# Where ScalarE rounds the weight chunks during block two's three-map heads

## The diff under test

In steps 0 to 4 of the attention, ScalarE takes its roundings from a new list with three places a step: ahead of the exponentials, between the first two copies and the third, and behind the third copy. Before, all stood at the second place, and each step rounded what the next step's units would need. Position 16 goes ahead of the exponentials of step 1, and position 17 behind its third copy. Position 19 goes ahead of the exponentials of step 3; position 20 moves from step 4 to the end of step 3. Positions 15 and 18 stay. What is computed is the same.

```diff
--- before.py
+++ after.py
@@ -283,6 +283,7 @@
     return [hd for j, hd in enumerate(HEADS_TWO) if len(hd.maps) == 3 and j + lag(HEADS_TWO, j) == i]
 
 
+Z2_ROUNDED = ((None, 15, None), (16, None, 17), (None, 18, None), (19, None, 20), (None, None, None))
 AFTER_F2, AFTER_DN = ("f1", "z2 0"), ("z2 1", "final")
 
 
@@ -1416,15 +1417,17 @@
 
             def attention(heads, tile, tt, between, after):
                 for i in range(len(heads) + STEPS_AFTER):
+                    between(i, 0)
                     if i < len(heads):
                         exps(heads[i], tile)
                     due = [hd for j, hd in enumerate(heads) if j + lag(heads, j) == i]
                     early = [hd for hd in due if len(hd.maps) == 3]
                     for hd in early:
                         copies(hd, tile, tt, (0, 1))
-                    between(i)
+                    between(i, 1)
                     for hd in due:
                         copies(hd, tile, tt, (2,) if hd in early else (0, 1, 2))
+                    between(i, 2)
                     after(i)
 
             def copy_row(c):
@@ -1535,7 +1538,7 @@
                         mix_high(0)
                         round_chunk("o", 1)
 
-                attention(HEADS_ONE, tile1, turned1, lambda i: None, after)
+                attention(HEADS_ONE, tile1, turned1, lambda i, place: None, after)
                 round_chunk("o", 2)
                 take_squares("f2", (0, 1))
                 round_chunk("o", 3)
@@ -1581,8 +1584,15 @@
                         copy_out(p)
                 round_to("z2", BEFORE_HEADS + 3)
 
-                def between(i):
-                    for p, half in Z2_BETWEEN[i + 1] if i + 1 < len(Z2_BETWEEN) else ():
+                def between(i, place):
+
+
+                    if i < len(Z2_ROUNDED):
+                        p = Z2_ROUNDED[i][place]
+                        if p is not None:
+                            round_to("z2", p + 2)
+                        return
+                    for p, half in Z2_BETWEEN[i + 1] if place == 1 and i + 1 < len(Z2_BETWEEN) else ():
                         if half == 0:
                             round_to("z2", p + 2)
```

## The computation

```python
h = rmsnorm(x, norm_mix)
proj = h @ w_in                      # 1024 x 7680: q, k, v of 24 heads, and three gates
q, k, v = heads(proj[..., :MIX_WIDTH]), ...
gates = sigmoid(proj[..., 3 * MIX_WIDTH:])
o_a = dilated_mixture(q[:, a_sl], k[:, a_sl], v[:, a_sl])   # 4 outputs of 3 heads each
o_b = moba_attention(...)                                   # 6 heads
o_c = stick_breaking_attention(...)                         # 6 heads
...
x = x + merged @ w_o
return x + square(relu(rmsnorm(x, norm_mlp) @ w_up)) @ w_down
```

## The kernel as it stood

| what | us |
|---|---|
| median of 3 runs (lowest to highest) | 1917.17 (1911.7 to 1919.98) |
| profiled execution: time, span | 1920.41, 1918.6 |
| PE busy in the span | 1857.8 (97%) |
| POOL busy | 1437.8 (75%) |
| ACT busy | 988.4 (52%) |
| DVE busy | 913.4 (48%) |
| steps of the three-map heads in the first layer, 1115 to 1190: PE busy | 71.15 of 75.00 |
| the same stretch: POOL, ACT, DVE busy | 43.64, 38.73, 36.03 |
| first mark of the stretch: exponentials of the first head | 1126.33 |

### Its profile

One profiled execution on the slowest core, in us unless ns is written; L12 is line 12 of the kernel. 1 busy time (PEld: TensorE's weight loads), 2 busy tenths in 40 slices (PEclk: granted clock), 3 DMA queues, 4 the chain that ended last, 5 costly groups with the idle time before them and its releaser, 6 DMA issues.

```text
span 1918.6 us, 37038 instructions
## 1 busy us (share of the span) xinstructions
PE 1857.8 (97%) x15544; PEld 1804.0 (94%) x15544; DVE 913.4 (48%) x1817; ACT 988.4 (52%) x1531; POOL 1437.8 (75%) x660
## 2 busy tenths in 40 slices
PE   6999998999999999889999999999999999999999
PEld 3999997999999998879999998999999999999999
DVE  3675597475148478854121634343311634343321
ACT  2544466544454445664445445575554444575543
POOL 1888872788878887548888965588898964588896
PEclk9999999999999999999999999999999999999999
DMA  9999752695689886436645643365664643455662
GB/s 315 360 348 302 258 182 82 224 366 182 193 301 367 301 296 187 132 132 221 195 156 183 215 153 116 131 194 176 198 198 159 216 154 111 132 189 179 193 210 88
DMA packets 357077, 397.94 MB, mean 207 GB/s; under 512 B 9016, under 2 KB 319024, under 8 KB 356912
## 3 DMA queue, kind: packets, MB, share of 16 engines
q1 hardware_dynamic: 356752, 395.38, 62.8%
q10 hardware_dynamic: 160, 0.20, 0.1%
HBM read 394.51 MB, written 1.05 MB: 206 GB/s over the span
## 4 chain that ended last, share of the span: by engine, by line
PE 86%; DVE 4%; SPq 3%; ACT 3%; DMA 2%; POOL 2%; issue 1%; ACTq 0%; DVEq 0%
PE bank L729 77%; POOL w_lo L695 2%; PE bank L1006 1%; PE bank L964 1%; SPq L590 1%; PE bank L760 1%; PE bank L764 1%; PE bank L761 1%; SPq L557 1%; ACT arena L1396 1%; SPq L554 1%; SPq L600 1%; PE bank L720 1%; DMA arena<-in_ada_w 1%; DMA ring<-in_ffn_w_in 1%
## 5 line engine op out<-in xcount | busy, mean ns | idle before, releaser
L695 POOL TENSOR_TENSOR w_lo<-ring,w_hi 128x1024 fp32r<-128x1024 f32 (+2 forms) x656 | 1437.6, 2218 | 465.9 <-ACT w_hi L1258 465.5
L1258 ACT ACTIVATE w_hi<-ring 128x1024 fp32r<-128x1024 f32 (+2 forms) x656 | 628.9, 983 | 401.7 <-PE bank L729 377.6
L729 PE MATMUL bank<-hn,w_hi 128*128 128x256 f32 x2752 | 772.0, 281 | 9.4 <-ACT arena L1575 4.9
L729 PE MATMUL bank<-hn,w_lo 128*128 128x256 f32 x2752 | 764.8, 278 | 0.0
L729 PE MATMUL bank<-hn_lo,w_hi 128*128 128x256 f32 x2752 | 764.7, 278 | 0.0
L729 PEld LDWEIGHTS bank<-hn,w_hi 128*128 128x128 f32 x2752 | 518.7, 188 | 14.7 <-ACT arena L1575 6.5
L729 PEld LDWEIGHTS bank<-hn,w_lo 128*128 128x128 f32 x2752 | 519.3, 189 | 0.0
L729 PEld LDWEIGHTS bank<-hn_lo,w_hi 128*128 128x128 f32 x2752 | 517.5, 188 | 0.9 <-issue 0.5
L729 PE MATMUL bank<-gated,w_hi 128*128 128x256 f32 x1408 | 244.4, 279 | 1.2 <-POOL w_lo L695 1.2
L729 PEld LDWEIGHTS bank<-gated,w_hi 128*128 128x128 f32 x1408 | 213.7, 188 | 1.4 <-POOL w_lo L695 1.4
L729 PE MATMUL bank<-gated,w_lo 128*128 128x256 f32 x704 | 196.1, 279 | 0.0
(11 more groups left out here) (237 smaller groups left out, 2433.4 us busy)
## 6 DMA issues: line engine op xcount, KB each, us to landing
ring<-in_ffn_w_in SPq DMA_DIRECT2D x88, 1024.0 KB, 7.4
ring<-in_w_in SPq DMA_DIRECT2D x72, 1024.0 KB, 5.2
arena<-in_ada_w SPq DMA_DIRECT2D x35, 2048.0 KB, 10.9
ring<-in_w_up SPq DMA_DIRECT2D x32, 1024.0 KB, 5.5
ring<-in_w_down SPq DMA_DIRECT2D x32, 1024.0 KB, 5.2
ring<-in_ffn_w_out SPq DMA_DIRECT2D x32, 768.0 KB, 5.4
ring<-in_ffn_w_out SPq DMA_DIRECT2D x32, 640.0 KB, 4.1
ring<-in_w_in SPq DMA_DIRECT2D x16, 512.0 KB, 3.7
```

What stands on the lines that cost most here:

```text
L695: pool.tensor_tensor(w_lo[:, q, ks], ring[:, r, k0:k0 + n], w_hi[:, q, ks], ALU.subtract) \
L729: last = mm(out, a, b, start=start and i == 0, stop=stop and i == 2)
L1258: f(w_hi[:, q, half * 4:half * 4 + n], ring[:, r, k0:k0 + n], ACT.Copy).then_inc(weights_rounded, 1)
```

## Forecast, written ahead of the run

The prediction took TensorE to bound the kernel. Waits of 2.0 and 1.5 us, less 1.0 us given back, made 2.5 us a layer, 5 us slower in all: 1922 us, range 1913 to 1930.

## On the chip

Change in run time: +0.42%.

The kernel after the change takes 1924.42 us (median of 15 runs, 1921.57 to 1936.34), the kernel before 1916.51 us (median of 15, 1911.70 to 1923.48 and one run of 4361.88). The ratio is 1.0042 with a 95% interval of 1.0024 to 1.0060: 8 us slower.

The account below looks back on a forecast made before the run.

Parts of the forecast that it names:

- TensorE bounds the stretch, and at most 3.85 us a layer can be won: Around block two's three-map heads, TensorE was busy 71.15 of 75.00 us, so the change could return at most 3.85 us a layer.
- The copy-out at position 16 hardly moves: ScalarE's copy-out, for which TensorE waited 1.81 us, still has two roundings ahead of it; little of that wait comes back.
- The first head's scalings meet a GpSimd run of four halves: VectorE's scalings, held by GpSimd's run lengthened by two halves of 2.37 us, end near 1140.3; TensorE waits 2.0 us.
- The same with chunk 21 (position 19) at the fourth head: A like collision of scalings and GpSimd's run, estimated at 1.5 us, partly from two roundings (1.95 us) before the copy-out.
- Earlier halves give back 1.0 us: GpSimd's halves, coming earlier, were to return perhaps 1.0 us a layer.
- The other side: VectorE slips scalings between GpSimd's halves; TensorE loses nothing, regains two thirds of its waits, 2.5 us a layer: 1912 us.

## Afterwards

### Why the prediction was right in direction and range, and too small in size

The prediction was 1922 us, within 1913 to 1930, 5 us slower; the measurement is 1924.42 us, 8 us slower.

"The stretch" is one layer's time from the start of the first head's exponentials to the start of the eighth's; it took 70.46 us before and 74.74 us after. The main cause of the outcome is that ScalarE's new rounding times place GpSimd's subtractions on top of VectorE's scalings, which are then held back until GpSimd's run ends, and that TensorE waits for both these and two copy-outs: its waits in one layer rose from 3.9 to 8.1 us. With the scalings in a form that GpSimd does not hold back, the same change cost 1.31 us a layer instead of 4.28, and only 0.3 us of it was idle time of TensorE.

- *TensorE bounds the stretch, and at most 3.85 us a layer can be won.* Right as a bound for this change: TensorE's busy time was 66.61 us before and 66.67 after. As a limit it was slightly low. With the scalings freed and the copy-outs ahead of the late roundings, the stretch went from 70.46 to 66.52 us, 3.94 us less, with 0.7 us of waits left, as TensorE's busy time was also 0.7 us shorter.
- *The copy-out at position 16 hardly moves, because two roundings still stand ahead of it, so its 1.81 us wait does not come back.* Right in the wait, 1.89 us after, but not for the whole reason. With two roundings fewer ahead of it, it should have started earlier. With the scalings freed it began 18.2 us after the first exponentials, against 18.1 us before, because the third copy ahead of it then waited 1.95 us for TensorE. After the change it began at 20.8 us: the second head's exponentials started 4.3 us later, as the maxima that they need stand behind the held scalings on VectorE, and TensorE came 2.75 us later as well.
- *The first head's scalings meet a GpSimd run of four halves, and TensorE waits 2.0 us for them.* Right, to the size: 1.97 us. They were forecast to end 14.0 us after the first exponentials began, and ended 14.04 us after.
- *The same with chunk 21 (position 19) at the fourth head, 1.5 us, partly because the copy-out there gets two roundings put in front of it.* This step failed, and it is the larger part of the miss. The run that chunk 21 lengthened held the third head's scalings for 7.05 us, and TensorE did not wait for them at all; nor did it when only positions 16 and 19 were moved. What cost time was position 20, rounded late. It stands directly ahead of the copy-out of position 17, whose wait rose from 0.65 to 2.54 us, and its own GpSimd run of 4.72 us held the fourth head's scalings, whose wait rose from 0.8 to 1.2. That is 2.3 us where 1.5 were priced: two waits in a row, and not one.
- *Earlier halves give back 1.0 us.* Mis-sized: the only wait that went was 0.4 us for a low part of the weights. So a layer's waits rose by 2.0 and 2.3 us, and by 0.35 for the turned maps' copies and the first copy-out, less 0.4: 4.2 us, not 2.5. That the forecast lay no further off is partly luck, since a collision that cost nothing was priced in place of one that did.
- *The other side, VectorE slipping its scalings between GpSimd's halves.* It happened far too slowly to help: a head's six scalings took 6.99 and 7.05 us against runs of 9.46 and 9.49 us, about one scaling to each of GpSimd's halves, and 2.1 us in the form that is not held.

What I had not seen is how unevenly the halves of the change weigh. Rounding positions 16 and 19 early, without the late places, lengthened the stretch by only 1.16 us, 1919.76 us for the kernel, though its 2.0 us wait was whole. Rounding positions 17 and 20 late, without the early places, made it 74.84 us long and the kernel 1929.11 us. Of those 4.4 us, 1.8 are idle time of TensorE (2.0 more for the copy-outs, 0.5 more for the scalings, 0.6 of other waits gone) and 2.6 are its busy time at a granted clock of 0.95. The idle time of the two halves, 1.0 and 1.8 us more than before, does not add up to the 4.2 us of both together: either half moves the time at which the next scalings meet the next GpSimd run. Why the clock fell in that kernel and not in the one with both halves, with the same waits for copy-outs, stays open.

The Trainium skill, page "SBUF — State Buffer", section "Who interferes with whom", says that a VectorE instruction in a mode using both port pairs and a GpSimd instruction exclude each other, each for its whole length. The rows agree where the six scalings end 0.8 us after a GpSimd run of 9.46 us; which mode they ran in, no run shows. The same section of the Trainium skill excepts the `tensor_scalar` form that also writes out its accumulator, and that agrees with 2.1 us for six beside a run of 9.45 us.

### What to carry to other kernels

Before moving work that feeds GpSimd, lay GpSimd's new runs over VectorE's SBUF-to-SBUF operations in the timeline: an engine that is half idle can still hold up the one that TensorE waits for. If two waits stand in a row on one chain, taking the first away only brings the second forward; here moving the copy-outs ahead of the late roundings cost 2.65 us with the scalings held and gave 5.3 us with them free. Price such a change wait by wait, and measure it on the stretch where it acts: where the granted clock was 1.00 throughout, the two layers of one execution agreed to 0.1 us, while the runs of one kernel scattered over 12 to 21 us where ten or more were taken, the one of 4361.88 us left out. Look at the granted clock of the stretch as well before a difference is put down to a wait.

### What the runs showed of the hardware that I had not expected

Short operations fare no better than long ones against a back-to-back GpSimd run: six scalings that need 1.46 us in all were spread over 7 us, even though GpSimd's run was of four separate instructions of 2.4 us. The first head's first three scalings after the change ended at 1128.63, 1131.05 and 1133.35, each about 0.1 us after one of GpSimd's halves did (1128.56, 1130.90, 1133.28): one scaling got in at each boundary, and the other three followed the run. A scaling of 2 columns (L1887) took 1.77 us beside a run and 0.17 us without. The form that also sums pays 2.1 us instead of 1.46, and won 2.9 us a layer in the kernel after.

With the copy-outs ahead of the late roundings, an idle time of 3.43 us of TensorE was followed by 5 us at a mean granted clock of 0.66. The projection's matmuls started every 0.21 us there instead of every 0.11, from 1171.6 to 1174.6: the lower of the two levels, 1.2 GHz instead of 2.4. That cost 2.3 us of the stretch. Shorter idle times were followed by such a dip in some executions and not in others. After the change neither 1.89 nor 2.54 us of idle time was, in either layer. With only positions 17 and 20 rounded late, the same 1.89 and the same 2.54 us in the first layer were each followed by 5 us at 0.66. In the kernel before, one of two layers had a dip (0.67 from 1577 to 1582) behind 1.81 us of idle time, the other did not.
